# Query latents projected from the gained input instead of the normalised one, with the cached-latent work reordered around it

## The chip, the cores and the metric

The kernel runs on one core of a Trainium2 chip. The metric is the device time of one execution in microseconds (us). The core's engines are TensorE (PE; PEld is its weight load), VectorE (DVE), ScalarE (ACT), GpSimd (POOL) and SyncE (SP). Each engine has its own instruction list and runs it in order; they meet only at semaphores. A change of 0.2% is 1.87 us here.

## The reference, cut to what matters

One inference step of a two-layer encoder over 320 frames: 256 frames of a new stream and 64 of a running one with 512 cached frames. Each layer normalises its input, projects it with `w_in`, sends the columns to four head groups, and closes with `w_out` and a gated feed-forward part. What the change touches is the head of the layer and group B (latent attention):

```python
def rms(x, g):
    return x * lax.rsqrt(jnp.mean(x * x, axis=-1, keepdims=True) + RMS_EPS) * g

h = rms(x, lp['norm_mix'])               # norm over 1024 features
proj = h @ lp['w_in']                    # q_lat: 256 of its columns, kv_lat 128, k_rp 32, ...
q = (rms(q_lat, lp['mla_q_norm']) @ lp['mla_wq_b'])
ckv_all = jnp.concatenate([past_ckv, rms(kv_lat, lp['mla_kv_norm'])], axis=1)
kv = ckv_all @ lp['mla_wkv_b']           # cached latents need no norm of x
```

The norm's rsqrt is one number per frame. It stands outside the sum over features, so `q_lat` can be had as (x * g) @ W, multiplied by that number afterwards.

## The kernel before, in words

Everything is fp32 and lies feature-major: `xT` holds x as 8 tiles (k = 0 to 7) of 128 features by 320 frames, `hT` the normalised input in the same shape, `mixT` the input of `w_out` (as `h3` also a scratch of the feed-forward part). `rstd` holds the norm's factor for each frame, on every partition. TensorE takes each fp32 matmul as two instructions, so a projection of 128 columns over 8 tiles is 16 instructions (`feature`, matmuls recorded at L776). PSUM has 8 banks; the program lists every use of a bank in order, and `claim` makes TensorE wait until the bank's previous use was read (`now_read`, or a step's `bank_read`). `step` makes an engine wait for its own instruction before the next one. No planner sets the order: the instruction lists are written out by hand, engine by engine.

**Layer 0, head.** The DMA queues of ACT and SP bring x, the gains and the first weight chunks (`ring`, five slots of 1 MB); POOL issues the cached latents (`pckv`, L619) and the two latent weights (`wqb` L621, `wkvb` L623) once the first weight chunk has landed, then a list of small tables. TensorE turns x into `ps`, DVE copies it to `xT`, ACT squares it. TensorE sums the squares with a matrix of ones (L754, bank use `ms1`), then turns the rows of norm gains (L850), which DVE copies to `cols` (L1675). ACT makes `rstd` from `ms1` (L1296, L1297). DVE makes the 8 tiles of `hT` (`normalise`, L1597), and TensorE's projection `ql0` waits for each of them (`wait_h`). Then come `ql1` with the turning of the cached latents in front of its last two tiles (L842), the turning of the other rows (L875, copied by DVE at L1701), a wait for that copy, and the cached latents' keys and values (`latents_out`, L857, four tiles kv3, kv5, kv6, kv4). After that `kvr` (L885), which uses `hT` and the bank of `ql0`, and `mo`, `mig`, `mfg`, `mv`.

**Layer 1, head.** The last feed-forward blocks of layer 0 finish x tile by tile; ACT squares each, DVE adds six of them up (L2137). TensorE does two tiles of `latents_out`, the remaining sum `ms1` (`norm_sum`, L764, three matmuls), the other two tiles, and then `ql0` and `ql1`.

**Beside it.** ACT squares `ql0` and `ql1` out of PSUM into `qls` (L1345), DVE copies them with the norm gain into `qlT` (L1689) and frees the bank; DVE and ACT take turns over the four cached key tiles (`key_stats` L1338, L1341; `key_copies` L1682, L1685). DVE's list for `kvr` starts at L1710, its copies of the gate input (L1728) and of the gate rows (L1732) free the banks that `mig` and `mv0` claim.

Of the kernel before, what the change touches and what calls it, by code (L numbers as in the profile page):

```python
# [16 lines left out]
ALU = mybir.AluOpType  # L17
ACT = mybir.ActivationFunctionType
# [180 lines left out]
def build(nc, I, O):  # L199
    with ExitStack() as ctx:  # L200
# [133 lines left out]
        h3 = mixT[:, :, :].rearrange("p k n -> p (k n)")[:, 0:3 * 4 * HT].rearrange("p (s k n) -> p s k n", s=3, k=4)  # L334
        dhf = dh[:, :, :].rearrange("p a n -> p (a n)")
# [67 lines left out]
        def bank(use, a, n, rows_=P):  # L403
            base = banks[use][0] * 512
            return flat[0:rows_, base + a:base + a + n]
# [4 lines left out]
        def need(eng, name, l, n, k=None):  # L410

            assert per.setdefault(name, n) == n, name
            eng.wait_ge(sem(name), l * n + (n if k is None else k))
# [314 lines left out]
        def _(pe):  # L728
# [10 lines left out]
            def turn_x(ks):  # L739
                pe.wait_ge(sem(f"x_loaded{ks[0] // (KT // 2)}"), 64 if ks[0] == 0 else 48)  # L740
                for k in ks:
                    for t in range(NT):
                        ins = nc.tensor.transpose(ps[:, k, t * P:(t + 1) * P], xtm[:, t, k * P:(k + 1) * P], ident)
                    ins.then_inc(sem("pre_filled"), 1)

            turn_x(range(0, KT // 2))
            turn_x(range(KT // 2, KT))
            claim(pe, "ms1", 0)
            for n, k in enumerate((0, 2, 4, 5, 6, 7)):
                if n < 2:  # L750
                    pe.wait_ge(sem("sq_pairs"), n + 1)
                else:
                    need(pe, "squared", 0, 2 * KT, k + 1)
                ins = mm(bank("ms1", 0, T), C("ones"), hT[:, k, 0:T], start=(k == 0), stop=(k == KT - 1))  # L754
# [12 lines left out]
            def feature(use, l, name, c, m, wait_h=False, ks=range(KT)):  # L767

                if ks[0] == 0:
                    claim(pe, use, l)  # L770
                    wait_chunk(pe, name, l)
                w = chunk(name, l, 256)
                for k in ks:
                    if wait_h:
                        need(pe, "normed", l, KT, k + 1)
                    ins = mm(bank(use, 0, T, m), w[:, k, c:c + m], hT[:, k, 0:T], start=(k == 0), stop=(k == KT - 1))  # L776
                if ks[-1] == KT - 1:
                    fill(ins, use)
# [66 lines left out]
            for l in range(DEPTH):  # L845

                if l == 0:
                    pe.wait_ge(sem("gain_rows"), 16)
                    pe.wait_ge(sem("x_turned"), 1)
                    nc.tensor.transpose(ps[:, 0, 0:NGAIN], rows[0:NGAIN, :], ident[0:NGAIN, 0:NGAIN]).then_inc(  # L850
                        sem("rows_turned"), 1)

# [6 lines left out]
                if l > 0:  # L859
                    need(pe, "past_T", l, 1)  # L860
                    latents_out(PAST_TILES[0:2])
                    norm_sum("ms1", l)
                    latents_out(PAST_TILES[2:])
                if l > 0:
                    pe.wait_ge(sem("recleared"), 6 * l)

                feature("ql0", l, "ql", 0, P, wait_h=True)
                feature("ql1", l, "ql", P, P, ks=range(0, 6))
                if l == 0:
                    past_latents(0)  # L870
                feature("ql1", l, "ql", P, P, ks=range(6, KT))
                if l == 0:
                    pe.wait_ge(sem("rows_loaded"), 16 * len(ROWLOADS))
                    pe.wait_ge(sem("x_turned"), KT)
                    nc.tensor.transpose(ps[:, 7, 0:NROWS], rows[:, :], ident[0:NROWS, 0:NROWS]).then_inc(  # L875
                        sem("rows_turned"), 1)
                    pe.wait_ge(sem("cols_ready"), 2)
                    need(pe, "past_T", l, 1)
                    latents_out(PAST_TILES)
# [400 lines left out]
        def _(act):  # L1280
# [35 lines left out]

            def norm_stat(use, l):
                wait_filled(act, use, l)
                rsqrt_(l, rstd[:, :], bank(use, 0, T), D, name="rstd", use=use)
# [6 lines left out]
            for l in range(DEPTH):  # L1326
                if l == 0:
                    squares(l, 0)
                if l > 0:
                    squares(l, 0, range(KT - 2, KT))  # L1330
                norm_stat("ms1", l)

# [10 lines left out]
                def latent_squares(p):  # L1343
                    wait_filled(act, f"ql{p}", l)
                    step(A(qls[:, p, 0:T], bank(f"ql{p}", 0, T), ACT.Square), "qlat_sq")  # L1345

                need(act, "arena_b", l, 1)
                if l > 0:
                    key_stats(PAST_TILES[0:2], 0)
                latent_squares(0)  # L1350
                if l > 0:
                    key_stats(PAST_TILES[2:], 2)
                if l == 0:
                    past_copy(0)
# [4 lines left out]
                need(act, "kvr_ms", l, 1)  # L1359
                step(A(small[:, 0:NT], small[:, 8:8 + NT], ACT.Ln, scale=1.0 / KVR, bias=eps_c[:, :]))  # L1360
                step(A(small[:, 3:3 + NT], small[:, 11:11 + NT], ACT.Ln, scale=1.0 / ROPE, bias=eps_c[:, :]))
                step(A(small[:, 0:6], small[:, 0:6], ACT.Exp, scale=-0.5), "kvr_rstd")

                if l == 0:
                    act.wait_ge(sem("cols_ready"), 2)
                need(act, "gif_abs", l, 1)
                step(A(lfr[:, :], lfr[:, :], ACT.Exp, scale=-1.0))
                step(A(lfr[:, :], lfr[:, :], ACT.Ln, bias=one_c[0:H, :]), "gif_ln")
# [22 lines left out]
                for p in range(2):  # L1391
# [4 lines left out]
                       qtm[:, :, :, :].rearrange("p t h e -> p (t h e)"), ACT.Square), "q_squared")  # L1396
# [3 lines left out]
                step(A(small[:, 20:44], small[:, 20:44], ACT.Exp, scale=-0.5), "q_rstd")  # L1400
# [152 lines left out]
                for q in range(NQ):  # L1553
                    if l == DEPTH - 1 and q == NQ - 1:
                        for t in range(2):
                            act.wait_ge(sem("y_turned"), t + 1)
                            step(A(yout[:, t, 0:512], ps[:, 6 + t, :], ACT.Copy), "y_out")
                        act.wait_ge(sem("y_turned"), 3)
                        step(A(yout[0:DEC, 2, 0:512], ps[0:DEC, 0, :], ACT.Copy), "y_out_s")
                        act.wait_ge(sem("y_turned"), 5)  # L1560
                        step(A(yout[:, 0:2, 512:768], ps[:, 1, :].rearrange("p (t n) -> p t n", t=2), ACT.Copy), "y_out")
                        act.wait_ge(sem("y_turned"), 6)
                        step(A(yout[0:DEC, 2, 512:768], ps[0:DEC, 2, 0:256], ACT.Copy), "y_out_s")
                    if l + 1 < DEPTH and q == NQ - 1:
                        past_copy(l + 1)
                    wait_filled(act, f"ya{q}", l)
                    step(A(p1c[:, q % 2, :], bank(f"ya{q}", 0, HT), ACT.Copy), "p1_copied")  # L1567
                    if q > 0 and l + 1 < DEPTH:
                        squares(l + 1, 0, range(2 * q - 2, 2 * q))
            act.wait_ge(sem("y_turned"), 7)  # L1570
# [7 lines left out]
        def _(dve):  # L1578
# [92 lines left out]
            for l in range(DEPTH):  # L1671
                if l == 0:
                    dve.wait_ge(sem("pre_filled"), KT)
                    dve.wait_ge(sem("rows_turned"), 1)
                    step(v.tensor_copy(cols[:, 0:NGAIN], ps[:, 0, 0:NGAIN]), "cols_ready")  # L1675
                now_made(dve, "arena_b")
# [10 lines left out]
                def query_latents(p):  # L1687
                    need(dve, "qlat_sq", l, 2, p + 1)
                    step(v.tensor_scalar(qlT[:, p, 0:T], bank(f"ql{p}", 0, T), col("q_norm", 2 * l + p), None, ALU.mult))  # L1689
                    now_read(dve, f"ql{p}")  # L1690
                    if p == 0:
                        return
                    step(v.memset(qlT[:, :, T:TP], 0.0), "qlat")
                    step(v.memset(qls[:, 0, T:TP], 0.0))
                    step(v.tensor_tensor(qls[:, 0, 0:T], qls[:, 0, 0:T], qls[:, 1, 0:T], ALU.add), "qlat")

                if l > 0:
                    key_copies(PAST_TILES[0:2], 0)
                else:
                    dve.wait_ge(sem("rows_turned"), 2)  # L1700
                    step(v.tensor_copy(cols[:, NGAIN:], ps[:, 7, NGAIN:NROWS]), "cols_ready")  # L1701
                query_latents(0)
                if l > 0:
                    key_copies(PAST_TILES[2:], 2)
                query_latents(1)
                if l == 0:
                    key_copies(PAST_TILES, 0)
                wait_filled(dve, "kvr", l)
# [8 lines left out]
                step(v.tensor_reduce(small[:, 11:14], sc[:, :, KVR:KVR + ROPE], AX.X, ALU.add), "kvr_ms")  # L1717
                need(dve, "kvr_rstd", l, 1)
# [7 lines left out]
                for p in range(2):  # L1726
# [9 lines left out]
                                            op0=ALU.mult, op1=ALU.max), "gif_abs")  # L1736
# [16 lines left out]
                need(dve, "gif_ln", l, 1)  # L1753
# [21 lines left out]
                need(dve, "q_squared", l, 1)  # L1775
# [12 lines left out]
                need(dve, "q_rstd", l, 1)  # L1788
# [398 lines left out]
```

## Time and profile before

| what | value |
|---|---|
| time, median of 3 runs (lowest to highest) | 934.12 us (933.2 to 934.5) |
| the profiled execution's own time, and its span | 933.06 us, 931.3 us |
| PE busy | 922.5 us (99%) |
| DVE busy | 495.3 us (53%) |
| ACT busy | 204.2 us (22%) |
| POOL busy | 444.4 us (48%) |
| chain that ended last: PE, DVE, DMA | 97%, 1%, 1% |
| granted TensorE clock | 0.999 |

The span is what the profiler saw between the first and the last instruction. The chain that ended last is followed back from the last instruction: it names, for each moment, the work that the end of the program waited for. A group of matmuls in it begins where the piece before ended; time between two pieces that neither covers is a wait.

### The profile page before, as it was taken

The page shows a single profiled execution, that of the slowest core. Times are in us where ns is not written, and L with a number is a line of the kernel's source. Part 1 is how long each engine was busy: PE and PEld are TensorE (multiplying, and loading weights), DVE is VectorE, ACT ScalarE, POOL GpSimd, SP SyncE. Part 2 cuts the span into 40 slices and gives each one's busy share as a digit, 9 for nine tenths or more (in the row PEclk, how much of TensorE's full clock was granted, in tenths as well). Part 3 has the DMA queues.
Part 4 walks back from the last instruction along what each step waited for, and adds up shares of the span by engine and source line. Part 5 has one row for each costly group of instructions (what it writes and reads, how often), then busy time and mean ns, then how long its engine had stood idle before and what let it go on. Part 6 is the DMA issues. An engine that isn't in the chain of part 4 may idle for free.

```text
span 931.3 us, 14894 instructions
## 1 busy us (share of the span) xinstructions
PE 922.5 (99%) x5718; PEld 811.5 (87%) x5718; DVE 495.3 (53%) x1009; ACT 204.2 (22%) x445; POOL 444.4 (48%) x469
## 2 busy tenths in 40 slices
PE   8999999999999999999999999999999999999998
PEld 6777877777999999999977678777799999999998
DVE  5474656854565656512253565578357565563221
ACT  2224264531100000100031243562310000110001
POOL 6210380124966666676411205503168666666670
PEclk9999999999999999999999999999999999999999
DMA  9959412119544544443443773112555555534321
GB/s 279 231 132 69 141 47 91 50 15 253 137 136 137 137 137 139 133 146 125 123 128 108 61 147 95 46 48 50 124 149 140 142 144 144 148 123 135 126 95 41
DMA packets 159635, 113.02 MB, mean 121 GB/s; under 512 B 10246, under 2 KB 157356, under 8 KB 159436
## 3 DMA queue, kind: packets, MB, share of 16 engines
q1 hardware_dynamic: 154660, 104.50, 38.8%
q0 software_dynamic: 4272, 6.80, 7.1%
q8 instruction: 46, 0.75, 0.3%
q10 hardware_dynamic: 632, 0.75, 0.3%
q14 instruction: 25, 0.20, 0.1%
HBM read 108.46 MB, written 2.27 MB: 119 GB/s over the span
## 4 chain that ended last, share of the span: by engine, by line
PE 97%; DVE 1%; DMA 1%; ACT 0%; issue 0%; SPq 0%; ACTq 0%; DVEq 0%
PE ps L1128 52%; PE ps L776 20%; PE ps L1085 7%; PE ps L1146 2%; PE ps L885 1%; PE ps L857 1%; PE ps L982 1%; PE ps L922 1%; PE ps L1023 1%; PE ps L1032 1%; PE ps L804 1%; PE ps L824 1%; PE ps L965 1%; DMA arena<-in_x_sample 1%; PE ps L1043 1%; PE ps L1064 0%
## 5 line engine op out<-in xcount | busy, mean ns | idle before, releaser
L776 PE MATMUL ps<-hT,ring 128*128 128x320 f32 x672 | 187.8, 435 | 2.2 <-DVE hT L1597 1.7
L776 PEld LDWEIGHTS ps<-hT,ring 128*128 128x128 f32 x672 | 124.5, 190 | 54.8 <-DVE hT L1597 3.9
L601 POOL TENSOR_TENSOR work<-ring 128x512 f32<-128x512 f32 (+1 forms) x66 | 81.8, 1239 | 154.5 <-issue 113.3
L1128 PE MATMUL ps<-mixT,ring 128*128 128x160 f32 x672 | 105.0, 299 | 0.0
L1128 PE MATMUL ps<-hT,work 128*128 128x160 f32 x672 | 98.5, 299 | 0.0
L1128 PE MATMUL ps<-hT,ring 128*128 128x160 f32 x672 | 98.1, 299 | 0.0
L1128 PEld LDWEIGHTS ps<-mixT,ring 128*128 128x128 f32 x672 | 95.8, 190 | 0.0
L1128 PEld LDWEIGHTS ps<-hT,ring 128*128 128x128 f32 x672 | 93.7, 190 | 0.3
L1128 PEld LDWEIGHTS ps<-hT,work 128*128 128x128 f32 x672 | 93.7, 190 | 0.0
L603 POOL TENSOR_TENSOR work<-ring 128x512 f32<-128x512 f32 (+1 forms) x66 | 82.2, 1246 | 5.2
L602 POOL TENSOR_TENSOR ring<-ring 128x512 f32<-128x512 f32 (+1 forms) x66 | 82.2, 1246 | 5.2
L604 POOL TENSOR_TENSOR work<-ring,work 128x512 f32<-128x512 f32 (+1 forms) x66 | 82.0, 1243 | 5.2
L1549 ACT ACTIVATE arena<-ps 128x160 f32<-128x160 f32 x42 | 12.8, 305 | 286.8 <-PE ps L1128 286.8
L1085 PE MATMUL ps<-mixT,ring 128*128 128x320 f32 x256 | 71.1, 434 | 0.0
L2120 DVE TENSOR_TENSOR arena<-arena,ps 128x160 f32<-128x160 f32 x8 | 2.6, 322 | 118.6 <-ACT arena L1567 118.6
L1085 PEld LDWEIGHTS ps<-mixT,ring 128*128 128x128 f32 x256 | 48.0, 190 | 19.3
L1128 PE MATMUL ps<-work,ring 128*128 128x160 f32 x352 | 55.6, 299 | 0.0
L1128 PE MATMUL ps<-mixT,work 128*128 128x160 f32 x336 | 52.5, 299 | 0.0
L1128 PE MATMUL ps<-arena,work 128*128 128x160 f32 x352 | 51.7, 299 | 0.0
L1128 PEld LDWEIGHTS ps<-work,ring 128*128 128x128 f32 x352 | 50.4, 190 | 0.0
L1128 PEld LDWEIGHTS ps<-arena,work 128*128 128x128 f32 x352 | 49.1, 190 | 0.0
L1128 PE MATMUL ps<-arena,ring 128*128 128x160 f32 x330 | 48.7, 299 | 0.0
(392 smaller groups left out, 1351.6 us busy)
## 6 DMA issues: line engine op xcount, KB each, us to landing
ring<-in_w_gu SPq DMA_DIRECT2D x88, 512.0 KB, 5.2
ring<-in_w_in SPq DMA_DIRECT2D x44, 512.0 KB, 7.1
ring<-in_w_down SPq DMA_DIRECT2D x32, 512.0 KB, 4.5
ring<-in_w_out SPq DMA_DIRECT2D x16, 512.0 KB, 4.5
ring<-in_w_down SPq DMA_DIRECT2D x16, 384.0 KB, 3.5
cst<-in_consts POOLq DMA_DIRECT2D x1, 1664.0 KB, 12.3
ring<-in_w_in SPq DMA_DIRECT2D x2, 640.0 KB, 5.5
arena<-r POOLq DMA_DIRECT2D x8, 160.0 KB, 17.0
```

The source lines that it names most:

```text
L601: step(tt(s3, a11, a21, ALU.subtract))
L602: step(tt(a21, a21, a22, ALU.add))
L603: step(tt(s2, a21, a11, ALU.subtract))
L604: step(tt(s4, a12, s2, ALU.subtract), "mixed")
L776: ins = mm(bank(use, 0, T, m), w[:, k, c:c + m], hT[:, k, 0:T], start=(k == 0), stop=(k == KT - 1))
L804: mm(bank(use, 0, 256), k[:, 0:128], q[:, 0:256], start=True, stop=True)
L824: ins = mm(bank(use, 200 + 64 * s, 64, e), a, b_, start=(t == tiles[0]), stop=(t == tiles[-1]))
L857: fill(mm(bank(f"kv{i}", 0, 512), lat, wkvb[:, :], start=True, stop=True), f"kv{i}")
L1085: ins = mm(bank(u, 0, T), w[:, k, (n % 2) * P:(n % 2 + 1) * P], mixT[:, k, :], start=(k == 6), stop=(k == 5), skip_group_check=True)
L1128: ins = mm(bank(use, at * HT, HT), left, right(k), start=(opens and k == 0 and at == 0), stop=(closes and k == n - 1), skip_group_check=True)
L1146: return mm(bank(use, 0, T), w[:, k, q * P:(q + 1) * P], xg[:, k, :], start=(k == 0), stop=(k == KT - 1))
L1549: step(A(p1c[:, j % 2, :], bank(f"fa{j}", 0, HT), ACT.Copy), "p1_copied")
```

## The change

The projection of the query latents takes x times the norm's gain (`xgm`, which lies in `mixT`) instead of the normalised input. In layer 0 DVE makes `xgm` tiles 0 to 3 as soon as the gains are turned, and ACT makes tiles 4 to 7 after `rstd`; in layer 1 ACT makes each tile after its square. DVE multiplies `ql0` and `ql1` by `rstd` when it takes them out of PSUM, once into `qls` (which ACT then squares in place) and once, with the gain, into `qlT`. The turning of the gain rows moves into the sum of squares. In layer 0 two tiles of the cached latents' products go ahead of the wait for the second part of `cols`, and ACT copies the turned cached latents ahead of its squares; in layer 1 two tiles of `ql0` go ahead of `ms1`, six behind it, and `latents_out` of the last two tiles behind them. DVE takes `ql0` out ahead of the key copies, and the sum of the squares stands behind them. Some semaphores are merged; their waits keep their places.

```diff
+        xgm = mixT
@@ TensorE
+            pe.wait_ge(sem("x_turned"), 1)
             claim(pe, "ms1", 0)
             for n, k in enumerate((0, 2, 4, 5, 6, 7)):
+                if n == 4:
+                    pe.wait_ge(sem("gain_rows"), 16)
+                    nc.tensor.transpose(ps[:, 0, 0:NGAIN], rows[0:NGAIN, :], ident[0:NGAIN, 0:NGAIN]).then_inc(
+                        sem("rows_turned"), 1)
...
-            def feature(use, l, name, c, m, wait_h=False, ks=range(KT)):
+            def feature(use, l, name, c, m, right=hT, ks=range(KT)):
...
-                    if wait_h:
-                        need(pe, "normed", l, KT, k + 1)
-                    ins = mm(bank(use, 0, T, m), w[:, k, c:c + m], hT[:, k, 0:T], start=(k == 0), stop=(k == KT - 1))
+                    if right is not hT:
+                        if l == 0 and k < KT // 2:
+                            pe.wait_ge(sem("cols_ready"), k + 2)
+                        else:
+                            pe.wait_ge(sem("mix_gained"), l * KT // 2 + k + 1 - (0 if l else KT // 2))
+                    ins = mm(bank(use, 0, T, m), w[:, k, c:c + m], right[:, k, 0:T], start=(k == 0), stop=(k == KT - 1))
...
                     latents_out(PAST_TILES[0:2])
+                    feature("ql0", l, "ql", 0, P, xgm, range(0, 2))
                     norm_sum("ms1", l)
+                    feature("ql0", l, "ql", 0, P, xgm, range(2, KT))
                     latents_out(PAST_TILES[2:])
-                if l > 0:
                     pe.wait_ge(sem("recleared"), 6 * l)
-
-                feature("ql0", l, "ql", 0, P, wait_h=True)
-                feature("ql1", l, "ql", P, P, ks=range(0, 6))
+                else:
+                    feature("ql0", l, "ql", 0, P, xgm)
+                feature("ql1", l, "ql", P, P, xgm, range(0, 6))
...
-                    pe.wait_ge(sem("cols_ready"), 2)
                     need(pe, "past_T", l, 1)
-                    latents_out(PAST_TILES)
+                    latents_out(PAST_TILES[0:2])
+                    pe.wait_ge(sem("cols_ready"), KT // 2 + 2)
+                    latents_out(PAST_TILES[2:])
+                need(pe, "normed", l, KT)
                 claim(pe, "kvr", l)
@@ ScalarE
+            def mix_gains(l, tiles):
+                for k in tiles:
+                    A(xgm[:, k, :], xT[:, k, :], ACT.Copy, scale=col("norm_mix", l * KT + k)).then_inc(sem("mix_gained"), 1)
...
                     squares(l, 0, range(KT - 2, KT))
+                    mix_gains(l, range(KT - 2, KT))
                 norm_stat("ms1", l)
+                if l == 0:
+                    act.wait_ge(sem("cols_ready"), 1)
+                    mix_gains(l, range(KT // 2, KT))
...
                 def latent_squares(p):
-                    wait_filled(act, f"ql{p}", l)
-                    step(A(qls[:, p, 0:T], bank(f"ql{p}", 0, T), ACT.Square), "qlat_sq")
+                    need(act, "qlat_raw", l, 2, p + 1)
+                    step(A(qls[:, p, 0:T], qls[:, p, 0:T], ACT.Square), "qlat_sq")
...
+                if l == 0:
+                    past_copy(0)
                 latent_squares(0)
                 if l > 0:
                     key_stats(PAST_TILES[2:], 2)
-                if l == 0:
-                    past_copy(0)
...
                         squares(l + 1, 0, range(2 * q - 2, 2 * q))
+                        mix_gains(l + 1, range(2 * q - 2, 2 * q))
@@ VectorE
                     step(v.tensor_copy(cols[:, 0:NGAIN], ps[:, 0, 0:NGAIN]), "cols_ready")
+                    for k in range(KT // 2):
+                        step(v.tensor_scalar(xgm[:, k, :], xT[:, k, :], col("norm_mix", k), None, ALU.mult), "cols_ready")
...
                 def query_latents(p):
-                    need(dve, "qlat_sq", l, 2, p + 1)
-                    step(v.tensor_scalar(qlT[:, p, 0:T], bank(f"ql{p}", 0, T), col("q_norm", 2 * l + p), None, ALU.mult))
+                    wait_filled(dve, f"ql{p}", l)
+                    step(v.tensor_tensor(qls[:, p, 0:T], bank(f"ql{p}", 0, T), rstd[:, :], ALU.mult), "qlat_raw")
+                    step(v.scalar_tensor_tensor(out=qlT[:, p, 0:T], in0=bank(f"ql{p}", 0, T), scalar=col("q_norm", 2 * l + p),
+                                                in1=rstd[:, :], op0=ALU.mult, op1=ALU.mult))
                     now_read(dve, f"ql{p}")
-                    if p == 0:
-                        return
+
+                def latent_sum():
                     step(v.memset(qlT[:, :, T:TP], 0.0), "qlat")
                     step(v.memset(qls[:, 0, T:TP], 0.0))
+                    need(dve, "qlat_sq", l, 2)
                     step(v.tensor_tensor(qls[:, 0, 0:T], qls[:, 0, 0:T], qls[:, 1, 0:T], ALU.add), "qlat")
...
-                if l > 0:
-                    key_copies(PAST_TILES[0:2], 0)
-                else:
+                if l == 0:
                     dve.wait_ge(sem("rows_turned"), 2)
                     step(v.tensor_copy(cols[:, NGAIN:], ps[:, 7, NGAIN:NROWS]), "cols_ready")
                 query_latents(0)
+                if l > 0:
+                    key_copies(PAST_TILES[0:2], 0)
                 if l > 0:
                     key_copies(PAST_TILES[2:], 2)
                 query_latents(1)
                 if l == 0:
                     key_copies(PAST_TILES, 0)
+                latent_sum()
```

## Rows read from the trace of the kernel before

**Rows 1.** The page: engine, busy us (share of span), instructions.

```profile
PE 922.5 (99%) x5718; PEld 811.5 (87%) x5718; DVE 495.3 (53%) x1009; ACT 204.2 (22%) x445; POOL 444.4 (48%) x469
```

**Rows 2.** Waits of PE: who for whom, us in total, times, longest.

```profile
PE ps L776 <- DVE hT L1597: 1.7, 1, 1.7
...
PE ps L857 <- DVE cols L1701: 0.4, 1, 0.4
```

**Rows 3.** The chain that ended last, layer 0's head: start us, us, what.

```profile
10.14 3.34 PE ps L754 x12
...
15.32 8.06 PE ps L776 x28
23.38 0.44 PE ps L842 x4
23.82 1.08 PE ps L776 x4
25.41 3.70 PE ps L857 x8
29.11 6.84 PE ps L885 x48
```

**Rows 4.** Timeline of PE, 0 to 62 us: start us, us, what [idle before].

```profile
13.40 0.23 PE L850 MATMUL ps<-cst,work 16*128 16x16 f32 x1
```

**Rows 5.** The chain that ended last, layer 1's head.

```profile
475.68 9.13 PE ps L776 x32
484.81 6.84 PE ps L885 x48
491.65 8.63 PE ps L776 x32
```

**Rows 6.** Timeline of PE, 440 to 520 us.

```profile
469.91 1.95 PE L857 MATMUL ps<-wkvb,work 128*128 128x512 f32 x4
471.70 2.12 PE L764 MATMUL ps<-hT,cst 128*128 128x320 f32 x6
```

**Rows 7.** Groups by line and shape: count | busy us, mean ns | idle before.

```profile
L1315 ACT ACTIVATE work<-xT,cols 128x320 f32<-128x320 f32 x8 | 4.5, 563 | 0.3
...
L2047 DVE TENSOR_TENSOR xT<-xT,ps 128x320 f32<-128x320 f32 x8 | 3.9, 488 | 13.8 <-PE ps L1085 13.8
...
L1632 DVE SCALAR_TENSOR_TENSOR mixT<-ps,cols,work 128x320 f32<-128x320 f32 x2 | 1.1, 551 | 2.3 <-PE ps L833 2.3
...
L1964 DVE TENSOR_SCALAR arena<-arena,c 128x323 f32<-128x323 f32 x2 | 0.8, 388 | 0.2
```

**Rows 8.** DMAs issued between 2.1 and 2.3 us: KB, us to landing.

```profile
work<-in_norm_mix ACTq DMA_DIRECT2D x1, 8.0 KB, 6.2
```

**Rows 9.** Timeline of POOL, 0 to 70 us.

```profile
12.24 0.92 POOL L619 DMA_DIRECT2D pckv<-in_cache_mla_ckv  x1 [1.78 <-DMA ring<-in_w_in]
...
13.88 0.58 POOL L623 DMA_DIRECT2D wkvb<-in_mla_wkv_b  x1
...
17.41 0.72 POOL L640 DMA_DIRECT2D bcn<-in_mla_kv_norm  x1
```

**Rows 10.** DMAs issued between 13.86 and 14.0 us.

```profile
wkvb<-in_mla_wkv_b POOLq DMA_DIRECT2D x1, 256.0 KB, 7.4
```

**Rows 11.** Timeline of DVE, 0 to 62 us and 440 to 520 us.

```profile
14.63 4.66 DVE L1597 SCALAR_TENSOR_TENSOR hT<-xT,cols,rstd 128x320 f32<-128x320 f32 x8 [0.69 <-ACT rstd L1297]
25.10 0.26 DVE L1701 COPY cols<-ps 128x92 f32<-128x92 f32 x1 [5.81 <-PE ps L875]
...
32.60 0.42 DVE L1685 TENSOR_REDUCE arena<-arena 128x4 f32<-128x256 f32 x1
36.05 0.18 DVE L1710 COPY mift<-ps 128x24 f32<-128x24 f32 x1 [3.03 <-PE ps L885]
...
486.60 0.49 DVE L1695 TENSOR_TENSOR arena<-arena 128x320 f32<-128x320 f32 x1
```

**Rows 12.** The largest load that POOL issues, at 27.23 us, to landing.

```profile
cst<-in_consts POOLq DMA_DIRECT2D x1, 1664.0 KB, 12.3
```

More of the change, by code:

```diff
@@ L845, in _ @@
             for l in range(DEPTH):
-                if l == 0:
[L848 to L851, printed above, removed]
                 def latents_out(tiles):
@@ L861, in _ @@
                     latents_out(PAST_TILES[0:2])
+                    feature("ql0", l, "ql", 0, P, xgm, range(0, 2))
                     norm_sum("ms1", l)
+                    feature("ql0", l, "ql", 0, P, xgm, range(2, KT))
                     latents_out(PAST_TILES[2:])
-                if l > 0:
                     pe.wait_ge(sem("recleared"), 6 * l)
-                feature("ql0", l, "ql", 0, P, wait_h=True)
-                feature("ql1", l, "ql", P, P, ks=range(0, 6))
+                else:
+                    feature("ql0", l, "ql", 0, P, xgm)
+                feature("ql1", l, "ql", P, P, xgm, range(0, 6))
                 if l == 0:
                     past_latents(0)
-                feature("ql1", l, "ql", P, P, ks=range(6, KT))
+                feature("ql1", l, "ql", P, P, xgm, range(6, KT))
                 if l == 0:
@@ L1352, in _ @@
                     key_stats(PAST_TILES[2:], 2)
-                if l == 0:
-                    past_copy(0)
                 latent_squares(1)
@@ L1357, in _ @@
                     key_stats(PAST_TILES, 0)
-                need(act, "kvr_ms", l, 1)
+                need(act, "kvr_gif_args", l, 2, 1)
                 step(A(small[:, 0:NT], small[:, 8:8 + NT], ACT.Ln, scale=1.0 / KVR, bias=eps_c[:, :]))
                 step(A(small[:, 3:3 + NT], small[:, 11:11 + NT], ACT.Ln, scale=1.0 / ROPE, bias=eps_c[:, :]))
-                step(A(small[:, 0:6], small[:, 0:6], ACT.Exp, scale=-0.5), "kvr_rstd")
+                step(A(small[:, 0:6], small[:, 0:6], ACT.Exp, scale=-0.5), "kvr_gif_done")
                 if l == 0:
-                    act.wait_ge(sem("cols_ready"), 2)
-                need(act, "gif_abs", l, 1)
+                    act.wait_ge(sem("cols_ready"), KT // 2 + 2)
+                need(act, "kvr_gif_args", l, 2, 2)
                 step(A(lfr[:, :], lfr[:, :], ACT.Exp, scale=-1.0))
-                step(A(lfr[:, :], lfr[:, :], ACT.Ln, bias=one_c[0:H, :]), "gif_ln")
+                step(A(lfr[:, :], lfr[:, :], ACT.Ln, bias=one_c[0:H, :]), "kvr_gif_done")
                 if l == 0:
@@ L1395, in _ @@
                 step(A(qsq[:, :, :, :].rearrange("p t h e -> p (t h e)"),
-                       qtm[:, :, :, :].rearrange("p t h e -> p (t h e)"), ACT.Square), "q_squared")
+                       qtm[:, :, :, :].rearrange("p t h e -> p (t h e)"), ACT.Square), "q_stats")
                 need(act, "q_ms", l, 1)
@@ L1399, in _ @@
                 step(A(small[:, 32:44], small[:, 56:68], ACT.Ln, scale=1.0 / ROPE, bias=eps_c[:, :]))
-                step(A(small[:, 20:44], small[:, 20:44], ACT.Exp, scale=-0.5), "q_rstd")
+                step(A(small[:, 20:44], small[:, 20:44], ACT.Exp, scale=-0.5), "q_stats")
                 for p in range(2):
@@ L1716, in _ @@
                 step(v.tensor_reduce(small[:, 8:11], sc[:, :, 0:KVR], AX.X, ALU.add))
-                step(v.tensor_reduce(small[:, 11:14], sc[:, :, KVR:KVR + ROPE], AX.X, ALU.add), "kvr_ms")
-                need(dve, "kvr_rstd", l, 1)
+                step(v.tensor_reduce(small[:, 11:14], sc[:, :, KVR:KVR + ROPE], AX.X, ALU.add), "kvr_gif_args")
+                need(dve, "kvr_gif_done", l, 2, 1)
                 if l == 0:
@@ L1735, in _ @@
                 step(v.scalar_tensor_tensor(out=lfr[:, :], in0=gff[:, :], scalar=-1.0, in1=gff[:, :],
-                                            op0=ALU.mult, op1=ALU.max), "gif_abs")
+                                            op0=ALU.mult, op1=ALU.max), "kvr_gif_args")
                 step(v.tensor_tensor(krn[:, :, :], krn[:, :, :],
@@ L1751, in _ @@
                     lam_tables()
-                need(dve, "gif_ln", l, 1)
+                need(dve, "kvr_gif_done", l, 2, 2)
                 step(v.scalar_tensor_tensor(out=lfr[:, :], in0=gff[:, :], scalar=0.0, in1=lfr[:, :],
@@ L1773, in _ @@
                 step(v.tensor_scalar(nm[:, 0:T], mro[:, :], -1.0, None, ALU.mult), "m_rows")
-                need(dve, "q_squared", l, 1)
+                need(dve, "q_stats", l, 2, 1)
                 q12 = qtm[:, :, :, :].rearrange("p t h e -> p (t h) e")
@@ L1787, in _ @@
                     now_read(dve, f"mq{p}")
-                need(dve, "q_rstd", l, 1)
+                need(dve, "q_stats", l, 2, 2)
                 step(v.tensor_tensor(q12[:, :, 0:HD], q12[:, :, 0:HD],
```

## The prediction

> **What bounds the kernel now.** I read the busy table first: TensorE is busy 99% of the span [rows 1], so only two things can move the end: TensorE's work and the moments in which it stands still. The change leaves its work as it is (the same matmuls, another right-hand operand). So the next view is the list of TensorE's waits. Two of its few entries lie where the diff is: 1.7 us for the first tile of `hT`, and 0.4 us for the second copy into `cols` [rows 2]. That list shows only standing still between instructions of some length; a projection that is fed too slowly hides in the busy time. For that I compare the chain's pieces of one kind. A projection pair that waits for nothing takes 8.63 us for 32 instructions, 0.27 each and 0.54 per matmul; the pair `ql0`, `ql1` of layer 1 takes 9.13 [rows 5]. The difference, 0.50, is `ql0` running at the pace at which DVE normalises: 4.66 us for eight tiles [rows 11], 0.58 a tile against 0.54 a matmul.
>
> **Layer 0, term by term.** The sum of squares ends at 10.14 + 3.34 = 13.48 and the turning of the gain rows at 13.63 [rows 3, 4]; `ql0` starts at 15.32. *First gap: 1.69.* The 28 instructions up to the cached latents' turning take 8.06 where 28 x 0.27 = 7.55 would do [rows 3, 5]. *Pace: 0.51.* *Wait for `cols`: 0.42*, the second row of [rows 2] with one digit more from its place in the chain (24.90 to 25.41, of which about 0.1 is the turning itself). Together 2.62.
>
> What must be there in time for the gap to close: the gains have landed by 2.3 + 6.2 = 8.5 [rows 8], the turning now stands at about 10.14 + 4/6 x 3.34 = 12.4. It costs TensorE what it cost before. With a DVE copy behind it (the larger one takes 0.26 [rows 11]) the gains are ready near 13.0. DVE's four multiplications are not in the trace in this form. The nearest row is 0.39 (one input in SBUF, a scalar per partition), the dearest bound 0.58 (normalising); I take 0.39 [rows 7, 11]. Tiles 0 to 3 are then ready at 13.4, 13.8, 14.2, 14.6, and TensorE takes them at 13.63, 14.17, 14.71, 15.25. At 0.58 each the last would be 0.1 late, no more. ACT's four at 0.56 [rows 7] start behind `rstd`, which was ready for DVE at 14.63 [rows 11] and comes some 0.15 later, since the turning now lies inside the sum: ready at 15.4, 15.9, 16.5, 17.1, taken at 15.8, 16.3, 16.9, 17.4. So neither stalls, with 0.3 to spare. Normalising moves off the path: about 14.8 to 19.5, wanted by `kvr` only near 27.
>
> What is late next: TensorE reaches the cached latents' turning (L842) at 13.63 + 7.55 = 21.18, two microseconds earlier than before, and waits there for all three of POOL's latent loads. The last, `wkvb`, was issued at 13.88 and landed 7.4 later, at 21.28 [rows 9, 10]. That alone makes a wait of 0.1, with signalling 0.2. The four DVE multiplications now run from 13.0 to 14.6, just while POOL issues `wqb` and `wkvb`. The trace has no one-input DVE operation from SBUF to SBUF beside a POOL issue, so I bound it: no delay, or all four in the way, 4 x 0.39 = 1.55. I take 0.3, about one operation, since POOL's issue beside DVE's normalising took 0.72 against 0.58 to 0.92 while DVE stood still [rows 9]. Wait 0.5, so layer 0 keeps 2.62 - 0.5 = 2.1.
>
> The Trainium skill speaks against the change here (SBUF — State Buffer, "SBUF: two separate sides"): a DVE operation of the kind `tensor_scalar` from SBUF to SBUF can hold the port pair it shares with GpSimd for the whole instruction, and descriptors for a DMA issued from GpSimd can't be written in that time. By that rule the delay would be nearer 1.55 and the sum nearer the first rival below. No row of this trace shows it.
>
> Behind that: `latents_out` starts at 22.9 and DVE's copy of the second rows takes 0.26 [rows 11], under the first two tiles (four of the eight instructions in 3.70 [rows 3], 1.85). DVE takes `ql0` and `ql1` out with two operations each, 0.49 + 0.55 [rows 7], where one stood before; the bank of `ql0` is free near 24.9 and claimed by `kvr` near 27. On DVE the key copies then ended at 33.02, and `kvr` was filled for it at 36.05 [rows 11]: 3.0 to spare. `kvr` comes 2.1 earlier and the sum of squares (some 0.9 with its two memsets) moves behind the copies, while these start about 0.9 earlier: near 0.9 is left. If it is used up, nothing is lost yet: the next bank that TensorE wants from DVE comes after `mo`, 8.6 of matmuls later.
>
> **Layer 1, term by term.** From 469.91 [rows 6] to `ql0` at 475.68 [rows 5] are 5.77. The work in it is four tiles of `latents_out` (3.70 for the same eight instructions [rows 3]) and three matmuls (6 x 0.27 = 1.62), 5.32. *Waits: 0.45.* They are covered by two matmuls of `ql0` (1.08), which need only tiles that were finished long before. *Pace: 0.50* [rows 5]. Sum 0.95. ACT's two gains in front of `rstd` cost 2 x 0.56 = 1.1, but `ms1` itself is filled 1.08 later by those two matmuls, so `rstd` comes about 1 later; normalising then ends near 480.8, wanted by `kvr` near 483.9. DVE's old list ended at 487.1 and `kvr` at 484.81 + 6.84 = 491.65 [rows 5, 11]: 4.6 to spare, of which 2 is spent. The gains made during the feed-forward part are six of 0.56 on an engine with little else to do; cover gone would cost nothing, since the next squares wait for x. The merged semaphores keep their waits: nothing.
>
> **Sum.** 2.1 + 0.95 = 3.05. The profiled execution took 933.06 (span 931.3), 1.06 under the median; its own time would become 930.0, and the median of 934.12 becomes 931.1.
>
> **Rivals.** *The latents land late.* All four multiplications hold POOL up, `wkvb` lands at 22.8, TensorE waits 1.75 in place of 0.5. Layer 0 keeps 0.9, the total is 1.8: 932.3. For it: the two are exactly beside each other. Against: four short operations with gaps. Chance 0.15.
>
> *Given back at a fixed load.* The first loads do not move with TensorE; if one that TensorE waits for later were the last, layer 0's gain would end there and only 0.95 would stay: 933.2. Against: the largest lands at 27.23 + 12.3 = 39.5 [rows 12], and between `kvr`'s end (35.95 [rows 3]) and the first wait for the tables lie `mo` and `mv`, 17 of matmuls. Or an instruction list on DVE or ACT that I took as covered is not. Chance 0.10.
>
> *Slower.* POOL is held up by the normalising too: the issue of `wkvb` then ends near 19.5, it lands 6.8 later (7.4 less the issue's 0.58 [rows 9, 10]), 26.3, and TensorE waits 5.1 at L842; 3.57 - 5.1 is 1.5 slower: 935.6. It decides from a landing at 24.75 on, where 2.62 + 0.95 is eaten up. Against: normalising stood beside POOL's issues before without stretching them [rows 9]. Chance 0.05.
>
> **How the numbers follow.** The forecast has 0.70; its own range is 930.1 (no wait at all at L842, and the runs' spread) to 931.9. The range 929.9 to 932.7 takes in the first rival and leaves out the other two. The bound of 0.2%, which is about what can be told from no change here, lies at 932.25: faster is nearly all of the forecast and half of the first rival, 0.76; no change the rest of these and the second, 0.19; slower 0.05.
>
> **What would show it.** Right: `ql0` starts near 13.6; 32 instructions of `ql0` and `ql1` take 8.6 plus the turning and a wait at L842 of 0.1 to 0.8; no wait at L857 for `cols`; `kvr` starts near 27.0 in layer 0 and 3.0 earlier than 484.81 in layer 1. Wrong: a wait at L842 over 1.5; gaps inside `ql0` behind ACT's tiles; a new wait at `kvr` for the bank of `ql0` or for the last normalised tile.

## The result, and the profile after

The changed kernel takes 929.58 us (median of 6 runs, 929.52 to 930.41) against 933.81 for the kernel before beside it (6 runs, 933.2 to 936.71): ratio 0.9949, 95% interval 0.9939 to 0.996. It is faster, in the direction that was forecast, but by 4.2 us by the medians where 3.05 were forecast, and it lies 0.3 below the lower end of the range. The two profiled executions differ by 3.53: 933.06 to 929.53.

The page's busy table and the two longest waits of TensorE inside the layers. The waits of [rows 2] are gone; what is left belongs to the gate rows, which the change doesn't touch:

```profile
PE 921.3 (99%) x5718; PEld 812.8 (88%) x5718; DVE 498.0 (54%) x1017; ACT 210.0 (23%) x457; POOL 444.1 (48%) x469
```

```profile
PE ps L908 <- DVEq L433: 0.3, 1, 0.3
PE ps L785 <- DVE work L1753: 0.3, 1, 0.3
```

The chain that ended last, layer 0's head (start us, us, what). L754 turns the gain rows, L785 are the projections, L851 turns the cached latents, L860 is `latents_out`, L891 `kvr`:

```profile
10.64 1.88 PE ps L760 x6
12.52 0.16 PE ps L754
12.69 1.27 PE ps L760 x4
13.96 7.54 PE ps L785 x28
21.50 0.44 PE ps L851 x4
...
23.11 3.45 PE ps L860 x8
26.56 6.84 PE ps L891 x48
```

Against [rows 3]: `ql0` starts at 13.96 instead of 15.32 (1.36 gained); 28 instructions take 7.54, the pace of a projection that waits for nothing, instead of 8.06 (0.52); nothing stands between the turning at 21.50 and the latents' products, which come 1.61 behind it instead of 2.03 (0.42); and these take 3.45 instead of 3.70 (0.25). Sum 2.55, which is the difference of `kvr`'s starts, 29.11 and 26.56. From the sum's end to `kvr` no engine's wait is in it any more; the 0.15 of standing still ahead of the first row shown, for POOL's second pair of squares, comes back further down.

The same chain in layer 1's head, from the cached latents' turning on:

```profile
461.38 0.44 PE ps L851 x4
461.82 5.71 PE ps L1134 x42
467.52 1.79 PE ps L860 x4
469.31 1.08 PE ps L785 x4
470.39 1.61 PE ps L770 x6
472.01 3.23 PE ps L785 x12
475.24 1.72 PE ps L860 x4
476.95 4.31 PE ps L785 x16
481.26 6.84 PE ps L891 x48
```

Every piece begins where the one before it ends. The turning of the cached latents in the kernel before:

```profile
463.93 0.44 PE ps L842 x4
```

From it to `kvr` are 19.88 (481.26 - 461.38) instead of 20.88 (484.81 [rows 5] - 463.93): 1.00 gained. From there to the end are 446.44 instead of 446.49. Between `kvr` of layer 0 and this turning both have 434.82.

### The profile page after: what moved, and what is told of

It reads as the page before. It is cut to its first block, busy times and chain, and to the rows that moved or that the text cites. A ratio compares the mean times of both kernels' runs of the same rounds, so it can differ in the third digit from the quotient of the medians.

```text
span 927.7 us, 14912 instructions
## 1 busy us (share of the span) xinstructions
PE 921.3 (99%) x5718; PEld 812.8 (88%) x5718; DVE 498.0 (54%) x1017; ACT 210.0 (23%) x457; POOL 444.1 (48%) x469
## 4 chain that ended last, share of the span: by engine, by line
PE 98%; DMA 1%; ACT 0%; DVE 0%; issue 0%; POOL 0%; SPq 0%; ACTq 0%; DVEq 0%; POOLq 0%
PE ps L1134 52%; PE ps L785 20%; PE ps L1091 8%; PE ps L1152 2%; PE ps L891 1%; PE ps L860 1%; PE ps L988 1%; PE ps L928 1%; PE ps L1029 1%; PE ps L1038 1%; PE ps L813 1%; PE ps L833 1%; PE ps L971 1%; DMA arena<-in_x_sample 1%; PE ps L1049 1%; PE ps L1070 0%
## 5 line engine op out<-in xcount | busy, mean ns | idle before, releaser
L785 PE MATMUL ps<-hT,ring 128*128 128x320 f32 x608 | 169.4, 434 | 0.4 <-DVE work L1753 0.3
L785 PEld LDWEIGHTS ps<-hT,ring 128*128 128x128 f32 x608 | 113.7, 190 | 45.8 <-DVE work L1753 1.0
L1134 PEld LDWEIGHTS ps<-hT,ring 128*128 128x128 f32 x672 | 93.7, 190 | 0.3
```

Source lines behind the costliest of these rows:

```text
L785: ins = mm(bank(use, 0, T, m), w[:, k, c:c + m], right[:, k, 0:T], start=(k == 0), stop=(k == KT - 1))
L1134: ins = mm(bank(use, at * HT, HT), left, right(k), start=(opens and k == 0 and at == 0), stop=(closes and k == n - 1), skip_group_check=True)
```

## The experiments

**What each layer is worth.** Two kernels undo one layer's part each.

```diff
# e1: layer 1 takes the normalised input, TensorE's old order; no ACT gains for it
+                    if right is not hT and l > 0:
+                        need(pe, "normed", l, KT, k + 1)
...
+                    ins = mm(bank(use, 0, T, m), w[:, k, c:c + m], (hT if l > 0 else right)[:, k, 0:T], start=(k == 0), stop=(k == KT - 1))
...
                     latents_out(PAST_TILES[0:2])
-                    feature("ql0", l, "ql", 0, P, xgm, range(0, 2))
                     norm_sum("ms1", l)
-                    feature("ql0", l, "ql", 0, P, xgm, range(2, KT))
                     latents_out(PAST_TILES[2:])
                     pe.wait_ge(sem("recleared"), 6 * l)
+                    feature("ql0", l, "ql", 0, P, xgm)
...
# e2: the same for layer 0, gains turned behind the sum, cols awaited ahead of all four latent tiles
```

In the undone layer DVE takes `ql0` and `ql1` out with a copy and a multiplication by the gain, without `rstd`; its list keeps the changed kernel's order.

> The changed kernel with layer 1's part undone: its query latents take the normalised input tile by tile, TensorE's old order (two tiles of latents_out, sum of squares, two tiles, ql0, ql1), no gain tiles on ScalarE; DVE's list stays. Theory A (each layer's gain is its own standing still and pace, and they add up): 1.00 us lost against the changed kernel, the stretch from the cached latents' turning to kvr in layer 1 is 20.9 again, layer 0 stays: about 930.6. Rival R (layer 0 is worth only the forecast's 2.1, since the latent loads hold it, and the rest of the 3.55 comes from layer 1): 1.4 lost, about 931.0.

> The changed kernel with layer 0's part undone: gains turned behind the sum of squares, query latents from the normalised input, the wait for the second copy into cols ahead of all four latent tiles. Theory A: 2.55 lost, kvr of layer 0 starts near 29.1 again, 932.1. Rival R: 2.1 lost, 931.7.

e1: 931.18 (930.72 to 932.12, 8 runs). Lowest against lowest 1.2 are lost, by the two profiled runs 1.24, by medians 1.6. Its chain at layer 1:

```profile
473.12 9.13 PE ps L787 x32
482.25 3.85 PE ps L892 x27
```

The projections take the 9.13 of [rows 5] again and `kvr` comes 0.99 later than in the changed kernel, layer 0 being equal. That is theory A's 1.00, by the trace; the medians alone would not have told A from R. Another 0.3 is lost further on, at a wait for ACT in the attention of layer 1 (0.2 in TensorE's list of waits); e2 has it as well, and I did not follow it. Why e1's runs go up to 932.1 at a mean clock of 0.999 or more stays open.

e2: 933.0 (932.37 to 934.19, 11 runs). Lowest against lowest 2.9 are lost, 2.55 and that 0.3; by medians 3.4. Its profiled run, the slowest of the eleven, showed something else. In the chain the 28 instructions behind the gap take 9.50 where the kernel before took 8.06 [rows 3]:

```profile
15.73 9.50 PE ps L780 x28
```

and the windows say why (stretch, its length, busy us of PE, PEld, DVE, ACT, POOL, then the granted TensorE clock, DMA share and GB/s):

```profile
14.00:16.00 2.00, 0.30 (x2) 0.30 (x2) 1.11 (x3) 0.96 (x2) 2.00 (x5) 1.00 1.12 351
16.00:18.00 2.00, 2.00 (x7) 1.10 (x6) 1.86 (x5) 0.00 (x0) 2.00 (x4) 0.77 1.06 330
18.00:20.00 2.00, 2.00 (x6) 1.20 (x5) 1.62 (x3) 0.00 (x0) 2.00 (x4) 0.50 1.03 359
20.00:22.00 2.00, 2.00 (x8) 1.40 (x7) 0.00 (x0) 0.00 (x0) 2.00 (x4) 0.87 1.09 301
```

Behind the standing still of 1.7 us (TensorE worked again from 15.73) the granted clock fell to 0.50, TensorE's lower level of 1.2 GHz, and came back some microseconds later. In the profiled run of the kernel before it stayed at 1.00 through the same gap:

```profile
18.00:20.00 2.00, 2.00 (x9) 1.09 (x8) 1.22 (x3) 0.00 (x0) 2.00 (x4) 1.00 1.01 356
```

So the gap I had priced at its length cost 1.4 more in this execution of e2.

**Is it the standing still?** Two kernels make the gap longer, one of them with matmuls on constants in it; a third fills the gap as it was.

```diff
# f2: the kernel before, in normalise
                 need(dve, "rstd", l, 2, 1)
+                if l == 0:
+                    for k in range(4):
+                        step(v.tensor_scalar(raw[:, k, :], xT[:, k, :], col(gain, k), None, ALU.mult))
# f3: f2, and f1: the kernel before, each with this behind the turning of the gain rows (range(14) and range(7))
+                    pe.wait_ge(sem("x_turned"), KT)
+                    for _ in range(14):
+                        mm(ps[:, 7, 0:P], ident, C("ones"), start=True, stop=True)
```

> The kernel before with four more DVE multiplications (into a scratch tile) ahead of layer 0's normalising, so that TensorE stands still 3.4 us instead of 1.7 behind the gain rows. Theory C (standing still there lets TensorE's granted clock fall to its lower level for some microseconds in part of the executions, as it did in the profiled run of e2, at 1.4 us each; the gap is why the kernel before has slower runs than its profiled one): the clock falls in most executions, the profile has a stretch at 0.5 behind the gap, the runs lie some 3.1 us over the fast runs of before, 936.4. Rival G (only the gap's length counts): 1.7 over, 935.0, and no more drops than before.

> As f2_longer_gap, with 14 matmuls of 128 columns on constants in the gap, whose result nobody reads. Theory C: the same length of the head, but no drop of the clock: 1.7 over the fast runs of before, 935.0, and none of its runs at a mean clock of 0.998 or less. Rival G: the same time as f2_longer_gap.

> The kernel before with seven matmuls of 128 columns on constants in its 1.7 us gap of layer 0, whose result nobody reads. Theory C: the gap keeps its length, the fast runs stay at 933.2, and no run has a mean clock of 0.998 or less; the median falls towards the fast runs. Rival: the same spread of runs as before, drops included.

f2: 937.52 (937.02 to 938.87), and all five runs have a mean clock of 0.996 to 0.998. f3: 935.88 (935.54 to 936.55), and all ten have 0.999 or 1.0. DVE has the same list in both. f2's windows, then f3's:

```profile
14.00:16.00 2.00, 0.00 (x0) 0.00 (x0) 1.24 (x4) 0.77 (x2) 2.00 (x5) 0.94 1.09 342
16.00:18.00 2.00, 0.12 (x1) 0.15 (x1) 1.89 (x4) 0.00 (x0) 2.00 (x4) 0.50 1.10 336
18.00:20.00 2.00, 2.00 (x4) 1.36 (x5) 1.89 (x4) 0.00 (x0) 2.00 (x4) 0.50 1.02 362
```

```profile
14.00:16.00 2.00, 2.00 (x20) 2.00 (x20) 1.24 (x4) 0.74 (x2) 2.00 (x4) 1.00 1.10 348
...
18.00:20.00 2.00, 2.00 (x8) 0.96 (x7) 1.86 (x5) 0.00 (x0) 2.00 (x4) 1.00 1.02 361
```

Idle TensorE, clock at 0.50; busy TensorE, clock at 1.00. For this gap theory C's mechanism holds and rival G falls. Its sizes were off: f2 was put at 936.4 and f3 at 935.0. The four multiplications take 2.2 in f3's chain and not 1.7 (0.40, then three of 0.56, with the pauses between them), so TensorE stood still 4.04 in f2 and not 3.4; and the fall cost 2.05 there (10.11 for the 28 instructions against 8.06 in f3), not 1.4.

f1: 933.35 with a highest of 933.61 in 11 runs, where the kernel before beside it had 4 of 15 between 934.4 and 935.3, two of them at 0.998. The median, which theory C wanted lower, did not move: the kernel before had 933.27. Over the three sets of runs whose clocks are on record the kernel before had 6 of 53 at 0.998 or less, all between 934.8 and 935.4, so 11 runs without one say little by themselves. All runs together say more: of the 64 with the gap of 1.7 as it was (the kernel before 53, e2 11) seven are at 0.998 or less, of the 71 of kernels that closed or filled it none. That the six fell at this gap is argued from e2 and f2; no trace of one was kept. The Trainium skill (TensorE: Matmul & The Clock Gate, "Part 1: The HAM clock gate") says that the low level is the default and activity lifts it; f2 and f3 agree with that much.

**The changed kernel again, and its median.**

> The changed kernel as it is, on the same chip. Theory C: no run with a drop, the runs in one group at 929.5 with some up to 1 us above (when x arrives late); 3.6 to 3.8 under the fast runs of before, and more under its median. Rival G: the same distance for fast runs and medians.

929.50 (929.47 to 930.23, 5 runs); the kernel before beside it 933.49 (933.07 to 934.88, 14 runs). In 11 runs of the changed kernel none has a clock under 0.999. Lowest against lowest the gain is 3.6 to 3.7, near the profiles' 3.5; by medians it was 4.2 and 4.0. But none of the 14 runs of the kernel before has a clock under 0.999 either, so in this set the 0.4 that the medians add is not the clock's, and theory C does not explain it.

**The wait for `cols`.**

```diff
                     need(pe, "past_T", l, 1)
-                    latents_out(PAST_TILES[0:2])
                     pe.wait_ge(sem("cols_ready"), KT // 2 + 2)
-                    latents_out(PAST_TILES[2:])
+                    latents_out(PAST_TILES)
```

> The changed kernel with one wait put back: all four tiles of latents_out in layer 0 wait for the second copy into cols. Theory A (a standing still costs its length and, on top, the first weight load and the filling of the pipeline behind it): the wait of 0.4 comes back and the eight instructions take 3.70 instead of 3.45, 0.65 lost. Rival (only the wait counts): 0.4 lost and 3.45.

930.18 (930.02 to 930.93). Its chain, from the second turning of x on:

```profile
9.33 1.53 PE ps L744 x12
...
14.73 7.54 PE ps L785 x28
...
23.87 0.46 issue
24.34 3.67 PE ps L860 x8
28.01 6.84 PE ps L890 x48
```

The wait of 0.46 is back and the products behind it take 3.67 instead of 3.45. `kvr` comes 28.01 - 26.56 = 1.45 later, of which 0.77 is a later head (14.73 against 13.96), so 0.68 is lost; by medians 0.6. Theory A's size: a standing still costs its length and some 0.2 more. That this is a weight load and the filling of the pipeline is not shown. The later head is no part of the edit: in this execution the second part of x landed late (TensorE began to turn it at 9.33; in the changed kernel's profile at 8.42), and this run was the slowest of the five, by 0.6.

**The latent loads.**

```diff
                     sem("latents_loaded"), 16)
+                for cdst, csrc in late:
+                    pool.dma_start(cdst, csrc, allow_slow_non_contiguous=True).then_inc(sem("cin_loaded"), 16)
                 pool.dma_start(wkvb[:, :], I["mla_wkv_b"][l]).then_inc(sem("latents_loaded"), 16)
...
-                    load_latents(0)
                     pool.wait_ge(sem("cleared_small"), 5)
-                    for cdst, csrc in CIN:
-                        pool.dma_start(cdst, csrc, allow_slow_non_contiguous=True).then_inc(sem("cin_loaded"), 16)
+                    load_latents(0, CIN)
```

> The changed kernel with the last latent load (wkvb) issued behind the four loads of the mLSTM state, about 2.4 us later, so it lands near 23.2 instead of 20.8. Theory A (TensorE comes to the latents' turning at 21.5 and had 0.7 to spare): a wait of 1.7 there, 1.7 to 1.8 lost, 931.3. Rival R (the landing is what holds layer 0): all 2.4 lost. If the loads never matter: 0.

`CIN` are the four loads of the mLSTM state. 931.71 (930.65 to 931.98, 11 runs). The chain through the load:

```profile
16.39 6.52 DMA wkvb<-in_mla_wkv_b
22.92 0.14 issue
23.05 0.63 PE ps L851 x4
```

The load lands at 22.91; TensorE was there at 21.7 and waited 1.35. `kvr` comes at 28.31, 1.75 later, 0.2 of it from x: 1.55 lost by a load that landed 2.15 later than in the changed kernel's profile (20.76, next paragraph). That is theory A's mechanism, the wait of 1.35 and 0.2 for the restart. The median lies 2.1 over the changed kernel's, nearer to rival R; it is the trace, where TensorE reaches L851 before the load, that speaks against R. In the changed kernel's own profile the landing is off the path.

**DVE beside POOL's loads.** In the changed kernel, DVE's four multiplications (timeline) and POOL's issue of `wkvb` beside them, with its landing (us after the issue's start):

```profile
13.03 1.83 DVE L1692 TENSOR_SCALAR mixT<-xT,cols 128x320 f32<-128x320 f32 x4
```

```profile
13.86 0.69 POOL L624 DMA_DIRECT2D wkvb<-in_mla_wkv_b  x1
```

```profile
DMA to landing us min/median/max: 6.9/6.9/6.9
```

The issue took 0.69 instead of 0.58 [rows 9] and the load landed at 20.76, earlier than before (21.28 [rows 9, 10]). In a0's profile, with the same multiplications, the issue took 0.58. To see whether more of it would count:

```diff
                         step(v.tensor_scalar(xgm[:, k, :], xT[:, k, :], col("norm_mix", k), None, ALU.mult), "cols_ready")
+                    for k in range(10):
+                        step(v.tensor_scalar(raw[:, k % 4, :], xT[:, k % 4, :], col("norm_mix", k % 4), None, ALU.mult))
```

> The changed kernel with ten more DVE multiplications from SBUF to SBUF (into a scratch tile) between its four and the normalising, so that DVE does such operations from 13.0 to about 19 while POOL issues its loads. Theory P (such an operation holds POOL's issue up for its length): POOL's issues between 14.5 and 19.6 take up to 0.39 longer each, its last load starts some 2 to 4 us after 27.3. Theory N (a tenth of a microsecond at most, as the 0.69 of wkvb against 0.58 before): the last load starts within 1 us of 27.3. The time is 929.5 by both, since the tables are wanted only at 57.

930.0 (929.84 to 930.25). The ten multiplications (durations ns min/median/max), then POOL's last load:

```profile
L1694 DVE TENSOR_SCALAR work<-xT,cols x10: 385/474/558, 14.7 to 19.2; 128x320 f32<-128x320 f32 x10
```

```profile
27.30 0.66 POOL L644 DMA_DIRECT2D cst<-in_consts  x1
```

POOL's last load starts at 27.30, where it started at 27.32 in the changed kernel. Theory P falls: it is DVE that is stretched, from 0.39 to as much as 0.56. That POOL's loads do it is argued, since no run has the ten without them; e5's first four took 0.39 each beside the issues of `wqb` and `wkvb`. The expected time was 0.5 too low, 0.3 of it for another reason: normalising now ends at 24.6, DVE copies into `cols` after it, and TensorE waits 0.3 for that.

**A version that beats both.** The waits left in the profile after are for the gate rows' banks.

```diff
# b1
     u += [(f"kv{i}", (i + 1,)) for i in range(3, KTILES)]
+    u += [("mig", (6,)), ("mfg", (7,))]
-    d("ql0", "ql1", "kvr", "mo0", "mo1", "mig", "mfg", "mv0", "mv1")
+    d("ql0", "ql1", "kvr", "mo0", "mo1", "mv0", "mv1")
# b2: b1, the sum of squares in the order 0, 4, 2, 5, 6, 7, and the latents' turning waits for pckv only
```

> The changed kernel with the two gate rows (mig, mfg) in PSUM banks 6 and 7, which are free then, instead of the two banks that mo and mv take turns with: the waits of mfg for DVE's copy of mo1 and of mv0 for its copy of mig go. Layer 0: 0.96 us between the cin turning and mv0 become 0.67; layer 1: 1.25 become 0.67. Sum 0.9 gained: 928.7. Rival: DVE's chain behind the gate rows then comes as late as before and makes the query norm wait: 0.

> b1_gate_banks with two more edits: in layer 0's sum of squares tile 4 goes ahead of tile 2, so that TensorE doesn't wait 0.2 for POOL's second pair; and the turning of the cached latents waits for their own load only, the two weights' loads are waited for by latents_out. 0.2 to 0.4 gained against b1_gate_banks, 927.7. Rival: x's arrival sets the head and both are hidden, 928.0.

b1: 928.04 (927.88 to 928.58), 1.46 under the changed kernel beside it. The chain of the changed kernel in layer 0, then b1's:

```profile
42.45 0.34 PE ps L908 x3
...
42.81 0.55 DVE work L1753
...
43.41 8.88 PE ps L785 x32
```

```profile
42.74 0.66 PE ps L909 x6
43.40 8.62 PE ps L786 x32
```

The six turnings take 0.66 without a break, and the pair behind them 8.62 instead of 8.88: again some 0.26 beyond the wait itself, which is what I had left out of the 0.9. b2: 927.93 (927.65 to 928.07), 0.1 under b1, which was measured on another chip; whether its two edits gain anything is not settled.

## Why the prediction was wrong

**Wrong, the size.** 931.07 was forecast and 929.58 measured, 1.5 apart. Two steps hold nearly all of it, 0.45 and 1.0.

*"Wait 0.5, so layer 0 keeps 2.62 - 0.5 = 2.1."* The mis-sized term. There was no wait at L851 in this profile: TensorE came at 21.50, not 21.18, and the load had landed at 20.76, not 21.28 + 0.3. A delay of 0.3 by DVE's multiplications is not seen; e5 shows that even fourteen of them leave POOL's list where it was. The rule of the Trainium skill that I set beside it (SBUF — State Buffer, "SBUF: two separate sides"), by which the descriptors wait while DVE holds the ports, is not what these runs show: POOL's issue grew by 0.1, DVE's operation by up to 0.18. Layer 0 kept 2.55. Part of that is luck: the load takes 6.9 to 7.7 from issue to landing in the profiles with this head, and in b1's, whose head is the same, it was late:

```profile
21.60 0.63 PE L852 MATMUL ps<-cst,pckv 128*128 128x128 f32 x4 [0.16 <-DMA wkvb<-in_mla_wkv_b]
```

There `kvr` came 0.34 later behind `ql0` than in the changed kernel's profile. In the five others (the changed kernel's, a0, e1, e3, e5) the load had 0.3 to 1.1 to spare.

*"1.06 under the median; its own time would become 930.0, and the median of 934.12 becomes 931.1."* The step that failed. I carried the distance of one profiled run to the median of three over to the changed kernel, as if it were the kernel's. It is the spread of the kernel before, and of few runs: its median over four sets is 933.81, 934.14, 933.49 and 933.27, so the distance to that profiled run goes from 0.2 to 1.1. The changed kernel's median lies 0.05 over its profiled run. A part of the spread is probably in the very gap that the change closes (f2, f3 and the seven of 64 runs); the larger part is at full clock, and its cause stays open. From the profiled 933.06 the forecast of 3.05 would have given 930.0, and 3.53 was measured.

**Right.** That TensorE's standing still and the pace of `ql0` are the gain, by layer: 0.95 forecast and 1.00 measured in layer 1 (e1 gives 0.99). That ACT and DVE deliver `xgm` in time: no wait in `ql0`; ACT's four took 1.92 together. That `kvr` waits for neither the bank of `ql0` nor the last normalised tile. That DVE's slack ahead of `kvr` shrinks but is not used up; the changed kernel's DVE timeline:

```profile
32.39 0.49 DVE L1715 TENSOR_TENSOR arena<-arena 128x320 f32<-128x320 f32 x1
33.50 0.18 DVE L1731 COPY mift<-ps 128x24 f32<-128x24 f32 x1 [0.62 <-PE ps L891]
```

**Right by errors that cancel.** The first gap was priced at 1.69 and gave 1.36, since the sum of squares, with the turning, ended 0.3 later. The turning inside it breaks the row of matmuls (the four behind it take 1.27 where 4 x 0.27 = 1.08 would do), so it does not cost "what it cost before". And TensorE stood still 0.15 for POOL's second pair at 10.64, with 1.88 for the six behind where 1.62 would do. The second part of x, which TensorE began to turn 0.2 earlier than before (8.42 against 8.61), gave some of this back. The products behind the wait gave 0.25 that I had not counted: I had taken 3.70 as their working time, and it held the restart.

**The rivals.** Latents that land late: e4 shows the mechanism and its price, the length of the wait and 0.2 more; DVE's multiplications do not trigger it, and the largest wait in a profile with this head is b1's 0.16. Given back at a fixed load: no, from `kvr` of layer 0 to the latents' turning of layer 1 both profiles run in step. Slower: no.

**Open.** Thirteen of the 53 runs of the kernel before lie between 933.9 and 934.9 with a mean clock of 0.999 or 1.0, more than those with a fall. A late x (e3's profiled run) can make such a run; f1 had none in 11, which is too few to say whether they too belong to the gap.

## What to carry to other kernels

Price a gap of a busy TensorE at its length, plus some 0.2 us for the matmuls behind it (0.19 to 0.26 in this kernel), and ask whether the granted clock falls behind it in some executions; matmuls whose result nobody reads, put into the gap, show which of the two it is. Sum against one execution's own time and don't carry its distance to a median over to another kernel: ask first what makes the runs differ. And a piece of the chain that follows a wait is not the price of its work: take the price from a piece that follows none.

## What the runs showed of the hardware

In e2's profile the granted clock fell to its lower level behind a standing still of 1.7 us, when TensorE was already at work again (0.77 in the stretch from 16 to 18); in f2's it fell within one of 4.0 us (0.50 from 16 on), and the other four runs of f2 have a mean clock of 0.998. It cost 1.4 us (e2) and 2.05 us (f2: 10.11 against 8.06 for the same 28 instructions). With matmuls whose result nobody reads in that stretch it stayed at 1.00 (f3's profile, and no run of ten under 0.999). A DVE multiplication from SBUF to SBUF took between 0.39 and 0.57 in a stretch in which POOL issued DMAs, while the issue of `wkvb` took 0.58 to 0.71.
